# Adaptive-norm condition weights by column-tile pairs, with the first two latent tiles multiplied chunk by chunk

**Profiler page.** One profiled execution on the slowest core, in us unless ns is written; L12 is line 12 of the kernel. 1 busy time (PEld: TensorE's weight loads), 2 busy tenths in 40 slices (PEclk: granted clock), 3 DMA queues, 4 the chain that ended last, 5 costly groups with the idle time before them and its releaser, 6 DMA issues.

```text
span 1345.9 us, 16948 instructions
## 1 busy us (share of the span) xinstructions
PE 1274.8 (95%) x6376; PEld 1011.9 (75%) x6376; DVE 771.5 (57%) x1126; ACT 406.8 (30%) x711; POOL 217.0 (16%) x163
## 2 busy tenths in 40 slices
PE   5988999999998989899999999999999999999997
PEld 2787999999983446665555555578899999999886
DVE  5532565565655497877787788854433333334643
ACT  2533211111123112344443444545441111112321
POOL 1011200000004200035445455500000000000000
PEclk9999999999999999899999999999999999999999
DMA  8321234434342120600000000032121101013511
GB/s 364 128 87 52 78 119 138 143 113 162 109 150 94 32 90 12 212 14 6 1 29 0 24 0 18 16 116 94 64 92 34 33 33 33 33 33 109 204 47 63
DMA packets 32607, 107.00 MB, mean 80 GB/s; under 512 B 3979, under 2 KB 8271, under 8 KB 31152
## 3 DMA queue, kind: packets, MB, share of 16 engines
q1 hardware_dynamic: 30832, 99.30, 20.8%
q10 hardware_dynamic: 1728, 7.08, 1.4%
HBM read 89.66 MB, written 16.66 MB: 79 GB/s over the span
## 4 chain that ended last, share of the span: by engine, by line
PE 55%; DVE 9%; issue 3%; ACT 1%; DMA 1%; DVEq 0%; SPq 0%; POOLq 0%; POOL 0%; ACTq 0%
PE bank L572 21%; PE bank L1022 14%; PE bank L891 6%; PE bank L916 4%; PE bank L784 2%; DVE amax_part L1859 2%; PE bank L872 2%; PE bank L1094 1%; PE bank L850 1%; DVE amax_part L1861 1%; PE bank L927 1%; DMA WR<-w_io_in 1%; DVE SCR L1892 1%; PE bank L1104 1%; PE bank L801 1%
## 5 line engine op out<-in xcount | busy, mean ns | idle before, releaser
L572 PE MATMUL bank<-H_r,WR_r 128*128 128x384 f32 x1728 | 352.1, 336 | 2.2 <-DVE H_r L2037 1.2
L572 PEld LDWEIGHTS bank<-H_r,WR_r 128*128 128x128 f32 x1728 | 303.0, 188 | 4.0 <-DVE H_r L2037 1.5
L572 PE MATMUL bank<-H_r,SCR_r 128*128 128x384 f32 x480 | 161.1, 336 | 0.0
L2193 POOL TENSOR_TENSOR fw<-fw,SCR 128x1024 f32<-128x1024 f32 x54 | 131.3, 2431 | 65.5 <-ACT SCR L1452 64.7
L1452 ACT ACTIVATE SCR<-bank 128x512 f32<-128x512 f32 x144 | 83.4, 598 | 107.1 <-PE bank L891 79.5
L572 PE MATMUL bank<-H_r,WX_r 128*128 128x384 f32 x384 | 99.6, 340 | 6.9 <-ACT SCR L1345 3.7
L2119 POOL TENSOR_SCALAR ssq<-ssq 128x1 f32<-128x1 f32 (+1 forms) x31 | 7.1, 228 | 560.9 <-ACT bank L1153 454.4
L572 PEld LDWEIGHTS bank<-H_r,SCR_r 128*128 128x128 f32 x480 | 90.6, 189 | 0.0
L1022 PE MATMUL bank<-KV_r 128*128 128x512 f32 x256 | 80.9, 392 | 0.0
L916 PE MATMUL bank<-SCR 128*64 128x512 f32 x288 | 78.7, 616 | 0.0
L572 PEld LDWEIGHTS bank<-H_r,WX_r 128*128 128x128 f32 x384 | 70.0, 191 | 8.4 <-ACT SCR L1345 4.6
(11 more groups left out here) (329 smaller groups left out, 2184.5 us busy)
## 6 DMA issues: line engine op xcount, KB each, us to landing
LATS<-w_mod_in SPq DMA_DIRECT2D x32, 512.0 KB, 3.4
SCR<-w_in_in SPq DMA_DIRECT2D x20, 512.0 KB, 3.6
SCR<-x_sample_in SPq DMA_DIRECT2D x16, 512.0 KB, 7.7
H<-w_mod_in SPq DMA_DIRECT2D x4, 2048.0 KB, 22.1
WR<-w_io_in SPq DMA_DIRECT2D x16, 512.0 KB, 3.5
sp_rows<-SCR SPq DMA_DIRECT2D x9, 512.0 KB, 2.6
KV<-sp_rows SPq DMA_DIRECT2D x9, 512.0 KB, 9.2
H<-w_oe_in SPq DMA_DIRECT2D x2, 2048.0 KB, 12.5
```

The costliest lines, as they stand in the source:

```text
L572: last = nc.tensor.matmul(out, l, r, start=(n == 0), stop=(n == len(pairs) - 1))
L2193: ptt(p_acc, pT[0] if kt == 1 else p_acc, pT[kt % 3], ALU.add).then_inc(p_added, 1)
```

**Old kernel.**

| what | value |
|---|---|
| time, median of 3 runs | 1349.06 us |
| profiled execution's own time | 1347.92 us |
| span of the profiled execution | 1345.9 us |
| mean granted TensorE clock (share of full) | 0.988 |
| PE busy | 1274.8 us, 95% of the span |
| DVE busy | 771.5 us, 57% |
| ACT busy | 406.8 us, 30% |
| PE busy in the stretch 0 to 24 us | 8.74 us |
| PE busy in 24 to 43 us | 19.00 us, DMA share 1.00 |
| PE busy in 43 to 58 us | 12.31 us, granted clock 0.89 |
| PE busy in 70 to 80 us | 7.95 us |
| PE busy in 80 to 100 us | 17.12 us, granted clock 0.91 |

**Reference program.**

```python
def ada_params(cond, w_mod, b_mod):
    mod = jax.nn.silu(cond) @ w_mod + b_mod
    shift, scale, gate = jnp.split(mod[:, None, :], 3, axis=-1)
    return shift, scale, gate
...
        hp = rmsnorm(xp, norm_g[i]) * (1.0 + sc_p) + sh_p
        hs = rmsnorm(xs, norm_g[i]) * (1.0 + sc_s) + sh_s
...
    proj = h @ w_in
    u_a, g_a, cq, ckv, krope, g_b = jnp.split(proj, SPLIT_E, axis=-1)
```

**Patch.** The four chunks of condition weights are laid out anew: chunk n holds the shift columns of column tiles 2n and 2n+1 and the scale columns of the same two, and comes in two transfers. After each chunk its columns are turned (`mod_columns(n)`), its bias added and its gains made (`modulation(n)`), and `layer_input` runs for the two column tiles it belongs to. The products of latent tiles 0 and 1 with the two column tiles follow chunk by chunk (`latent_pair`), one chunk behind. Three pairs of banks alternate between the latent tiles instead of two. The remaining token tiles' transposes are spread over latent tiles 2 to 4, and the second half of the filter network's range reduction and its second sine come later on their engines. The buffers of the weights, rows and `f_r` move; semaphore counts follow.

```diff
@@ -141,8 +141,8 @@
         mod_part = split(amax_part[:, :], 8)
-        wm = [split(H[:, 4096 * i:4096 * (i + 1)], KT) for i in range(4)]
-        mod_rows = KR_[:, 2304:2304 + 2 * D]
+        wm = [[split(H[:, a:a + 2048], 4) for a in (2304 * i, H2 + 2304 * i)] for i in range(4)]
+        mod_rows = [KR_[:, 2304 + 512 * i:2816 + 512 * i] for i in range(2)]
...
@@ -336,7 +336,7 @@
         def input_bank(e):
-            return 4 + e % 3 if e < 8 else 4 + e % 2
+            return (4 if e < KT else 6) + e % 2
@@ -390,7 +390,8 @@
             for i in range(4):
-                sp.dma_start(wm[i], T["w_mod"][i]).then_inc(wm_in[i], 16)
+                for r in range(2):
+                    sp.dma_start(wm[i][r], T["w_mod"][i, :, 4 * r:4 * r + 4, :]).then_inc(wm_in[i], 16)
@@ -580,7 +581,7 @@
                     for j in range(4):
-                        last = nc.tensor.matmul(bank[32 * j:32 * (j + 1), b, 0:w.shape[2]], cond_wide[:, 2 * (4 * r + j):2 * (4 * r + j) + 32], w[:, 4 * r + j, :],
+                        last = nc.tensor.matmul(bank[32 * j:32 * (j + 1), b, :], cond_wide[:, 2 * (4 * r + j):2 * (4 * r + j) + 32], w[r][:, j, :],
@@ -597,7 +598,7 @@
                 for n, (a, width) in enumerate(CHUNKS):
-                    last = nc.tensor.matmul(bank[0:FO, 4 + n, 0:width], w[0:rows, 0:FO], f_z[0:rows, a:a + width], start=True, stop=True)
+                    last = nc.tensor.matmul(bank[0:FO, n, 0:width], w[0:rows, 0:FO], f_z[0:rows, a:a + width], start=True, stop=True)
@@ -605,63 +606,80 @@
                 pe.wait_ge(mr_cp, n + 1)
-                for m in range(4 * n, 4 * n + 4):
-                    last = nc.tensor.matmul(bank[:, 7, 2 * m:2 * m + 2], mod_rows[:, m * P:(m + 1) * P], sel[:, :], start=True, stop=True)
-                if n == 3:
-                    last.then_inc(mod_T, 1)
+                if n:
+                    pe.wait_ge(mod_made, 2 * n)
+                for m in range(4):
+                    last = nc.tensor.matmul(bank[:, 7, 8 * n + 2 * m:8 * n + 2 * m + 2], mod_rows[n % 2][:, m * P:(m + 1) * P], sel[:, :], start=True, stop=True)
+                last.then_inc(mod_T, 1)
+
+            def input_T(e):
+
+                ch, k = divmod(e, KT)
+                a, width = CHUNKS[ch]
+                tiles = range(a // P, (a + width) // P)
+                if k == 0:
+                    pe.wait_ge(x_n, tiles[-1] + 1)
+                if 2 <= e < KT or e >= KT + 2:
+                    pe.wait_ge(h_full, e - 1)
+                for n, t in enumerate(tiles):
+                    last = nc.tensor.transpose(bank[:, input_bank(e), n * P:(n + 1) * P], xs[:, t, k * P:(k + 1) * P], ident[:, :])
+                last.then_inc(x_T, 1)
+
+            def latent_step(t, j, k):
+
+                a, b = ((0, RANK), (RANK, LAT))[j]
+                for n, (x, w) in enumerate(((0, 0), (0, 1), (1, 0))):
+                    last = nc.tensor.matmul(bank[:, 2 * (t % 3) + j, 0:b - a], hT[x][:, k, t * P:(t + 1) * P], w_lat[w][:, k, a:b],
+                                            start=(k == n == 0), stop=(k == KT - 1 and n == 2), skip_group_check=True)
+                return last
+
+            def latent_pair(n):
+
+                pe.wait_ge(h_lo, 2 * n + 2)
+                if n % 2 == 0:
+                    pe.wait_ge(wl_lo, n // 2 + 1)
+                for t in range(2):
+                    for j in range(2):
+                        for k in (2 * n, 2 * n + 1):
+                            last = latent_step(t, j, k)
+                    if n == 3:
+                        last.then_inc(l_mm, 1)
+
+            def latents(t, between):
+
+                if t in (4, PROMPT):
+                    pe.wait_ge(h_lo, 2 * KT + KT * (t // PROMPT))
+                if t >= 3:
+                    pe.wait_ge(l_lat, t - 2)
+                for j in range(2):
+                    for k in range(KT):
+                        last = latent_step(t, j, k)
+                        between(KT * j + k)
+                last.then_inc(l_mm, 1)
             pe.wait_ge(f_sin, 1)
             hidden(fw2, FO)
             pe.wait_ge(cond_made, 1)
             pe.wait_ge(consts_made, 6)
             for n in range(4):
-                pe.wait_ge(wm_in[n], 16)
-                cond_rows_times(n, wm[n]).then_inc(wm_used, 1)
+                pe.wait_ge(wm_in[n], 32)
+                cond_rows_times(6, wm[n]).then_inc(wm_used, 1)
+                input_T(2 * n)
+                input_T(2 * n + 1)
+                mod_columns(n)
                 if n:
-                    mod_columns(n - 1)
-                    if n < 3:
-                        keep_busy(12, n - 1)
-            mod_columns(3)
-
-            def input_T(e):
-
-                ch, k = divmod(e, KT)
-                a, width = CHUNKS[ch]
-                tiles = range(a // P, (a + width) // P)
-                if k == 0:
-                    pe.wait_ge(x_n, tiles[-1] + 1)
-                if e == 0:
-                    pe.wait_ge(f_sin, 2)
-                if e >= 3:
-                    pe.wait_ge(h_full, e - 2 if e < 8 else e - 1)
-                for n, t in enumerate(tiles):
-                    last = nc.tensor.transpose(bank[:, input_bank(e), n * P:(n + 1) * P], xs[:, t, k * P:(k + 1) * P], ident[:, :])
-                last.then_inc(x_T, 1)
-
-            def latents(t, between=None):
-
-                pe.wait_ge(h_lo, (8, 16, 24)[t // 4])
-                if t >= 2:
-                    pe.wait_ge(l_lat, t - 1)
-                for j, (a, b) in enumerate(((0, RANK), (RANK, LAT))):
-                    for k in range(KT):
-                        for n, (x, w) in enumerate(((0, 0), (0, 1), (1, 0))):
-                            last = nc.tensor.matmul(bank[:, 2 * (t % 2) + j, 0:b - a], hT[x][:, k, t * P:(t + 1) * P], w_lat[w][:, k, a:b],
-                                                    start=(k == n == 0), stop=(k == KT - 1 and n == 2), skip_group_check=True)
-                        if between:
-                            between(KT * j + k)
-                last.then_inc(l_mm, 1)
-
-            for e in range(KT):
-                input_T(e)
-                if e >= 3:
-                    keep_busy(3, 3)
-            pe.wait_ge(wl_lo, 1)
-            latents(0, lambda n: input_T(8 + n - 12) if n >= 12 else None)
-            pe.wait_ge(small_in, 16 * 6)
-            for j in range(2):
-                last = nc.tensor.transpose(bank[:, 7, j * P:(j + 1) * P], ckc[:, j * P:(j + 1) * P], ident[:, :])
-            last.then_inc(l_T, 1)
+                    latent_pair(n - 1)
+                else:
+                    keep_busy(12, 6)
+            latent_pair(3)
+
+            def cache_T():
+
+                pe.wait_ge(small_in, 16 * 6)
+                pe.wait_ge(h_full, 3 * KT)
+                for j in range(2):
+                    last = nc.tensor.transpose(bank[:, 7, j * P:(j + 1) * P], ckc[:, j * P:(j + 1) * P], ident[:, :])
+                last.then_inc(l_T, 1)
@@ -671,10 +689,27 @@
                 last.then_inc(l_T, 1)
-            latents(1, lambda n: input_T(12 + n // 4) if n % 4 == 0 else None)
+            def between(t):
+
+                def step(n):
+                    if t == 2 and n >= 8 and n % 2 == 0:
+                        input_T(KT + (n - 8) // 2)
+                    if t == 3 and n % 2 == 0:
+                        input_T(KT + 4 + n // 2)
+                    if t == 4:
+                        if n < 8 and n % 2 == 0:
+                            input_T(2 * KT + 4 + n // 2)
+                        if n == 8:
+                            cache_T()
+                        if n in (9, 12, 15):
+                            lat_T((n - 9) // 3)
+                    if t > 4 and n == 8:
+                        lat_T(t - 2)
+
+                return step
+
             for t in range(2, NT):
-                latents(t, (lambda n: input_T(16 + n // 2) if n % 2 == 0 else None) if t == 2 else None)
-                lat_T(t - 2)
+                latents(t, between(t))
...
@@ -1250,7 +1285,7 @@
                 for j in range(2):
-                    last = nc.scalar.activation(junk_l[j], bank[:, 2 * (t % 2) + j, 0:RANK], ACT.Square,
+                    last = nc.scalar.activation(junk_l[j], bank[:, 2 * (t % 3) + j, 0:RANK], ACT.Square,
@@ -1262,26 +1297,31 @@
                 nc.scalar.copy(keysT[:, :, (t + 1) * P:(t + 2) * P], src[:, 1]).then_inc(l_cp, 1)
+            def mod_row(n):
+
+                act.wait_ge(wm_used, n + 1)
+                if n >= 2:
+                    act.wait_ge(mod_T, n - 1)
+                nc.scalar.copy(mod_rows[n % 2], bank[:, 6, :]).then_inc(mr_cp, 1)
+
             for t in range(4):
                 first_square(t)
             sine(0)
             for n in range(4):
-                if n == 2:
-                    sine(1)
-                act.wait_ge(wm_used, n + 1)
-                nc.scalar.copy(mod_rows[:, n * 512:(n + 1) * 512], bank[:, n, :]).then_inc(mr_cp, 1)
```

(117 more changed lines are left out.)

**Outcome.** Faster: a run takes 1.3% less time than it did.

The kernel takes 1332.61 us after the change (median of 4 runs, 1330.78 to 1333.47) and 1349.05 us before it (1346.74 to 1350.37): a ratio of 0.9874, 95% interval 0.9854 to 0.9895, or 16.4 us. The profiled execution took 1333.06 us, with a span of 1331.1 us. The first matmul of the next stage (the products of the other input columns) is a landmark that hardly depends on what comes later.

The account below looks back on a forecast made before the run. TensorE was taken to be bound by a chain, not its own work. 16 us gained in tiles 0 and 1, later gains and losses about equal, less 1 us for stalls: 15 us net, 1349 to 1334 us, range 1328 to 1342.

Parts of the forecast that it names:

- The mechanism: Ahead of the first latent matmul: TensorE is bound by a chain, not its own work, and the change removes the barrier.
- Tiles 0 and 1 end at 55.5 instead of 71.7 us: Latent stage: after the last portion, tiles 0 and 1 end at about 55.5 us instead of 71.7.
- four portions: Products of latent tiles 0 and 1: four groups of 24 matmuls, about 3.1 us each.
- the second chunk follow at about 29.5 us: Condition weights: chunk 0 multiplied from 24 us at the low clock, its columns done by about 29.5 us.
- three rounds of 6.7 us: Per chunk on TensorE: 1.9 us condition product, about 1.7 us transposes and columns, a 3.1 us portion.
- starting the last portion near 52 us: Tiles 0 and 1: the last portion waits for the last two column tiles and starts near 52 us.
- 16 us gained: Latent tiles 0 and 1: their end at about 55.5 us instead of 71.7 gains 16 us.
- The old waits of some 5 us shrink, but later squares and the second sine give back about as much: Other seven tiles: third bank pair shrinks waits of some 5 us; ScalarE work before the second token group returns about that.
- a danger: Per-chunk round trips halve TensorE's clock, portions take 6 us, tiles 2 to 4 stall: 1354 us; chance of slower 0.04.

**Why the prediction was right in the time, and where its sum was wrong.**

The forecast was 1334 us, 15 us faster, and 1332.6 us came. The mechanism was the one named: TensorE was held up by a chain of condition weights, shift and scale, and eight column tiles through ScalarE and VectorE, with filler (matmuls on the identity that nobody reads) and waits in it, and the change gives it products instead. The sum behind the forecast had two errors of some 5 us that cancelled, so that the time came out within 1.4 us is in part luck.

**The main cause.** The change took away two barriers ahead of the first latent product: shift and scale made for all columns at once, and latent tiles (48 matmuls for 128 tokens each) that start only with all eight column tiles of the width. The change moves the first matmul of the stage behind the latent products from 134.98 to 118.63 us, 16.35 us earlier. With both barriers put back, and everything else of the change kept, that matmul starts 10.1 of these us later again, at 128.76 us, and the kernel took 1343.21 us. Counted from the start of the second chunk's product, ahead of which the traces stray by up to 1.6 us, it is 10.6 us. One barrier alone put back costs 5.2 us (shift and scale together) or 6.5 us (whole tiles), and 6.6 or 7.9 us counted in this way. The other 6.2 us come from the rest of the change: the third pair of PSUM banks and the new place of the other tokens' transposes, squares and norms. With two pairs put back the same point came 6.4 us late (8.05 us counted in this way), after one wait of 5.6 us at tile 2.

**Tiles 0 and 1 end at 55.5 instead of 71.7 us: nearly right, in part by luck.** Tile 2 follows at about 57.4 us. The forecast had cut the products of tiles 0 and 1 into four portions, one for each chunk of condition weights. The parts held: 1.92 us for a chunk's product, about 1.7 us between that and the portion, 3.1 us for a portion. Two others were off and partly cancelled. The forecast let the second chunk follow at about 29.5 us and left out the 24 filler matmuls (2.9 us) that the change keeps ahead of it; its product started at 33.13 us. And three rounds of 6.7 us from 29.5 us give 49.6 us, so that starting the last portion near 52 us allowed some 2.4 us for its wait, which took only 0.67 us.

**"16 us gained" there: mis-sized.** Tile 2 starts 14.2 us earlier, not 16. And tiles 0 and 1 of the kernel before also held the transposes of 8 of the 24 input steps between their matmuls, 0.36 us each (60.14 less 59.78 us), 2.9 us in all. The change does them in later tiles, so some 11.3 us are gained here. The run with both barriers, where tile 2 starts 10.6 us later than after the change, points to the same size.

**"The old waits of some 5 us shrink, but later squares and the second sine give back about as much": wrong.** Nothing was given back. From tile 2 on TensorE waits 0.2 us in the latent tiles, and ScalarE, with the squares and the sine behind it, waits 0.33 us for TensorE's first transpose of the second token group, not the other way round. ScalarE's timeline after the change:
```profile
57.05 1.05 ACT L1188 ACTIVATE WX<-SCR 128x1024 f32<-128x1024 f32 x1
...
59.75 1.15 ACT L1281 ACTIVATE KV<-KV 64x1152 f32<-64x1152 f32 x1
61.23 0.78 ACT L1199 ACTIVATE KV<-bank,modc,gsc 128x512 f32<-128x512 f32 x1 [0.33 <-PE bank L625]
```
So some 5 us too much were taken for the first two tiles (16 against 11.3) and some 5 us too little for the later ones (nothing, against the 5 us that are left of the 16.35), and the total came out right by luck.

**The clock was left out of the gain.** It was priced only as a danger: TensorE waiting per chunk at half the clock, and a time of 1354 us. It did the opposite: the low clock behind the waits of before went with the waits, about 2.9 us by the granted clock of two stretches (0.68 and 0.59 over 4 us each). How much hangs on it a pair of runs shows. With the products of tiles 0 and 1 put behind all four chunks the next stage started 4.9 us late, with waits of 1.85 and 0.67 us and then a granted clock of 0.77 from 43 to 58 us, a mean of times at 1.2 and at 2.4 GHz. With filler in those waits the clock was 1.00, and from the fourth chunk's product to the next stage it took 79.90 us instead of 82.97 us: 3.1 us of clock alone. The Trainium skill, page "TensorE: Matmul & The Clock Gate", section "HAM oscillation — how this bites in real kernels", says that a wait for data between groups of matmuls, if it is long enough, makes the next group start at the lower clock. The trace agrees in kind, with 0.77 against 1.00; the Trainium skill's example has one longer wait for each group, and here two short ones were enough.

**The banks.** The Trainium skill, page "Perfetto Trace Analysis", section "Optimization Strategy", says that a repeating gap on the engine that should be saturated can mean that PSUM or SBUF has run out of room for the next tile. Here it was one gap rather than a repeating one, 5.6 us at tile 2 with two bank pairs against 0.2 us (at tile 3) with three, and the cause is the one named there.

What stays open: the 6.2 us were not split by a run between the third pair and the new place of transposes, squares and norms, since fewer banks force another order. By its trace, the kernel before waits 2.0 us in tile 2 for the prompt tokens' normalised values and 2.9 us at tile 3 for a pair of banks, and loses about 1.6 us to the clock behind that; the run with both barriers has none of the three.

**What to carry to other kernels.**

A step that waits for all of its inputs, behind another step that does so too, can be cut along the dimension in which both are separable; here a chunk of weights that holds everything a column tile needs lets products start after a quarter of the chain. Count work that merely changes place on both sides of the sum: here 2.9 us of transposes looked like gain in one stretch and were paid in the next. And fill the waits with real work first: here they cost their own length and then, for some microseconds, the clock.

**What was not expected of the hardware.**

Short waits were enough to lower the clock. In the run with the products behind the chunks TensorE waited 1.85 and 0.67 us, with a few transposes between, and the first latent matmuls then followed each other in about 0.21 us instead of 0.12 us, until about 53 us: 3.1 us lost for 2.5 us of waiting. In the kernel after the change a single wait of 0.67 us ahead of the last portion left the clock at 1.00 (52 to 60 us), and so did one of 1.61 us ahead of tile 0 in the run with both barriers.
